# The final stage of a decoder layer merged into the last steps of its expert stage

### What is the reference?

```python
def stick_breaking(q, k, v, start, bias):       # sample: 512 cached keys and values, 8 heads of 64
    ...
    return jnp.einsum('bhqk,bkhd->bqhd', a, v.astype(jnp.float32))
def memory_attention(q, mem_k, mem_v):          # 256 memory rows, 4 heads of 128
    ...
    return jnp.einsum('bhlm,bmhd->blhd', p, mem_v.astype(jnp.float32))
def moe(x2d, ...):                              # 64 experts, 8 for each token
    ...
    yb = lax.map(expert_block, (row_tok.reshape(n_blocks, MOE_BLOCK), block_e))
    routed = jnp.zeros((T + 1, D)).at[row_tok].add(yb.reshape(n_rows, D) * row_w[:, None])[:T]
    ...
f = moe(h, ...)
y = layer_norm(DN_ALPHA * h + f, ln2_g, ln2_b)
```

### Which lines change?

The sample value products take four samples at a time, at chunks 18, 21, 24 and 27. The DRAM rows are set to zero during the merge phase. The final stage is gone as a phase: in the expert stage VectorE adds 22 loads of 128 rows (all rows with index 3 to 7, and two of tile 3) from a ring of six buffers as they land, TensorE takes indices 0 to 2 of tiles 0 to 2, and the norm goes over ScalarE (centre, square, scale), VectorE (gain) and GpSimd (shift).

```diff
+NRING = 6
+KPE = 3
+CHOICES = [(k, t) for k in range(TOPK - 1, KPE, -1) for t in range(NT)] + [(KPE, t) for t in (3, 0, 1, 2)] + [(k, NT - 1) for k in range(KPE - 1, -1, -1)]
+EARLY = len(CHOICES) - 1
...
-    K0, M0, V0, W0 = 5, 13, 18, 25
+    K0, M0, VALUES, PICKS = 5, 13, (18, 21, 24, 27), (20, 23, 26, 30)
...
             freed_in = [K0 + m for m in range(8)] + [M0 + m // 2 for m in range(8)] + \
-                       [V0 + m // 2 * 2 for m in range(8)] + [W0 + m // 2 for m in range(8)]
+                       [VALUES[m // 4] for m in range(12)]
...
             def values(i):
 
-                mem, b = divmod(2 * i, NB)
+                mem, g4 = divmod(i, 2)
                 n = 2 if mem else PG
                 pe.wait_ge(s["mem_ptc"], 1) if mem else pe.wait_ge(s["sb_a"], 1)
-                if i >= 2:
-                    pe.wait_ge(s["v_masked"], i // 2)
-                for o in range(2):
-                    m = 2 * NB + 2 * i + o
-                    pe.wait_ge(s_kv[m % 4], kv_total(m))
+                if i:
+                    pe.wait_ge(s["v_masked"], i)
+                for j in range(4):
+                    m = 2 * NB + 4 * i + j
+                    pe.wait_ge(s_kv[j], kv_total(m))
                 for p in range(n):
-                    for o in range(2):
-                        j, g4 = (b + o) % 4, b // 4
-                        w = pmt[:, p, 16 * g4:16 * g4 + 32] if mem else ad[:, p, 4 * g4:4 * g4 + 4, :].rearrange("p b h -> p (b h)")
-                        ins = nc.tensor.matmul(g.PS[32 * j:32 * j + 32, 7, :], w, KV[(2 * i + o) % 4][:, p, :],
-                                               start=p == 0, stop=p == n - 1)
-                ins.then_inc(s["v_used"], 2)
+                    w = pmt[:, p, 16 * g4:16 * g4 + 32] if mem else ad[:, p, 4 * g4:4 * g4 + 4, :].rearrange("p b h -> p (b h)")
+                    for j in range(4):
+                        ins = nc.tensor.matmul(g.PS[32 * j:32 * j + 32, 7, :], w, KV[j][:, p, :], start=p == 0, stop=p == n - 1)
+                ins.then_inc(s["v_used"], 4)
...
-                if V0 <= n < V0 + NB and (n - V0) % 2 == 0:
-                    values((n - V0) // 2)
-                if W0 <= n < W0 + NB // 2:
-                    values(NB // 2 + n - W0)
-                if n in (22, 26, 28, 30):
-                    pick((22, 26, 28, 30).index(n))
+                if n in VALUES:
+                    values(VALUES.index(n))
+                if n in PICKS:
+                    pick(PICKS.index(n))
...
+            def clear(n):
+                sp.dma_start(g.y_dram[n * 8 * P:(n + 1) * 8 * P, :].rearrange("(p j) d -> p j d", p=P),
+                             zero[:, :].unsqueeze(1).to_broadcast([P, 8, D])).then_inc(s_cleared, 16)
+
             load_branch_weights(sp, g, x, s_first)
+            sp.wait_ge(s_zero, 1)
+            clear(0)
+            clear(1)
+            sp.dma_start(g.y_dram[4 * 8 * P:T * TOPK, :], zero[0:NB * TOPK, :]).then_inc(s_cleared, 16)
             for i in range(2):
                 sp.wait_ge(s_mm, KC * (i + 1))
                 sp.dma_start(W[i][:, :, :], x["w_o"][i * 512:(i + 1) * 512, :].rearrange("(c p) n -> p c n", p=P)).then_inc(g.s_bw[i], 16)
+                clear(2 + i)
+            sp.wait_ge(s_cleared, 80)
...
+            nc.vector.memset(zero[:, :], 0.0).then_inc(s_zero, 1)
...
+        flat = lambda v: v.rearrange("p j k f -> p (j k f)").rearrange("p (s d) -> p s d", d=D)
+        ring = g.OT[:, :, :].rearrange("p c t -> p (c t)")[:, 0:NRING * D].rearrange("p (s d) -> p s d", d=D)
+        acc, late = hrow, [flat(WG[w][:, :, :, :]) for w in (1, 2, 3)]
+        spare = flat(WG[0][:, :, :, :])
+        srow, gain, shift = late[0][0:NB * TOPK, 3, :], late[1][:, 3, :], late[2][:, 3, :]
+        dgv = [xg[w][:, :, :].rearrange("p q c -> p (q c)").rearrange("p (i m) -> p i m", m=P) for w in (1, 2)]
+        dg = lambda k, t: dgv[(3 * k + t) // 6][:, (3 * k + t) % 6, :]
+        sw, swt = sb("sample_w", [NB, NB, TOPK]), sb("sample_wt", [NB * TOPK, NB])
+        tsum, tneg, tvar, trs = (sb(n, [P, NT]) for n in ("tile_sum", "tile_neg_mean", "tile_sq", "tile_rstd"))
+        ssum, sneg, svar, srs = (sb(n, [NB, 1]) for n in ("sample_sum", "sample_neg_mean", "sample_sq", "sample_rstd"))
+        choice = lambda k, t: g.y_dram[t * P * TOPK:(t + 1) * P * TOPK, :].rearrange("(p k) d -> p k d", k=TOPK)[:, k, :]
...
-            sp.wait_ge(s["y_done"], NE)
-            sp.sem_inc(s["o_y"], 1)
+
+            def ring_in(n, sems, used):
+                if n >= NRING:
+                    sp.wait_ge(used, n - NRING + 1)
+                k, t = CHOICES[n]
+                sp.dma_start(ring[:, n % NRING, :], choice(k, t)).then_inc(sems[n % NRING], 16)
+
+            def landed(e):
+                sp.wait_ge(s_y[e % 2], 16 * XG * (e // 2 + 1))
+
+            landed(NE - 6)
+            landed(NE - 5)
+            for n in range(4 * NT):
+                ring_in(n, s_ring, s["used"])
+            sp.wait_ge(s["gu_done"], NE - 2)
+            landed(NE - 3)
+            for t in range(NT - 1):
+                sp.dma_start(late[0][:, t, :], choice(2, t)).then_inc(s_late[2][t], 16)
+            landed(NE - 4)
+            for n in range(4 * NT, 5 * NT):
+                ring_in(n, s_ring, s["used"])
+            sp.wait_ge(s["gu_done"], NE)
+            sp.dma_start(gain, x["ln2_g"].partition_broadcast(P)).then_inc(s["norm_loaded"], 16)
+            sp.dma_start(shift, x["ln2_b"].partition_broadcast(P)).then_inc(s["norm_loaded"], 16)
+            landed(NE - 2)
+            for t in range(NT - 1):
+                sp.dma_start(late[1][:, t, :], choice(1, t)).then_inc(s_late[1][t], 16)
+            for n in range(5 * NT, EARLY):
+                ring_in(n, s_ring, s["used"])
             with sp.If(total > 0):
...
+            landed(NE - 1)
+            ring_in(EARLY, s_ring, s["used"])
+            for t in range(NT - 1):
+                sp.dma_start(late[2][:, t, :], choice(0, t)).then_inc(s_late[0][t], 16)
+                if t == 0:
+                    sp.dma_start(srow, g.y_dram[SEQ * TOPK:T * TOPK, :]).then_inc(s["sample_rows"], 16)
+            for p, t in enumerate((3, 0, 1, 2)):
+                if p == 3:
+                    sp.wait_ge(s["sample_out"], 1)
+                    sp.dma_start(y["y_sample"].rearrange("b o d -> (b o) d"), spare[0:NB, 1, :]).then_inc(s["stored"], 16)
+                sp.wait_ge(s["tile_out"], p + 1)
+                sp.dma_start(y["y_prompt"][0, t * P:(t + 1) * P, :], acc[:, t, :]).then_inc(s["stored"], 16)
+            sp.wait_ge(s["stored"], 16 * 5)
...
                 step(BODY - 1, u, last=u >= NW - 1)
-            for b in range(2):
-                pool.wait_ge(s_y[b], 16 * XG * NE // 2)
-            total = pool.value_load(g.over[0:1, NE:NE + 1], min_val=0, max_val=NOV)
             with pool.If(total > 0):
+                for b in range(2):
...
+            pool.wait_ge(s["norm_loaded"], 32)
+
+            def tile_shift(p, t):
+                pool.wait_ge(s["tile_gained"], p + 1)
+                pool.tensor_tensor(acc[:, t, :], acc[:, t, :], shift, ALU.add).then_inc(s["tile_out"], 1)
+
+            tile_shift(0, 3)
+            tile_shift(1, 0)
+            tile_shift(2, 1)
+            pool.wait_ge(s["sample_norm"], 1)
+            pool.tensor_tensor(spare[0:NB, 1, :], spare[0:NB, 1, :], gain[0:NB, :], ALU.mult).then_inc(s["sample_link"], 1)
+            pool.wait_ge(s["sample_link"], 1)
+            pool.tensor_tensor(spare[0:NB, 1, :], spare[0:NB, 1, :], shift[0:NB, :], ALU.add).then_inc(s["sample_out"], 1)
+            tile_shift(3, 2)
...
+            pe.wait_ge(s["sample_spread"], 1)
+            nc.tensor.transpose(g.PS[0:NB * TOPK, 7, 0:NB], sw[:, :, :].rearrange("p b k -> p (b k)"), g.ident[0:NB, 0:NB]).then_inc(s["sample_turned"], 1)
+
+            def late_products(k, t):
+                pe.wait_ge(s_late[k][t], 16)
+                for h in range(2):
+                    ins = nc.tensor.matmul(g.PS[:, 2 * t + h, :], dg(k, t), late[2 - k][:, t, h * 512:(h + 1) * 512], start=k == KPE - 1, stop=k == 0)
+                return ins
+
+            pe.wait_ge(s["diagonals"], KPE * (NT - 1))
+            for k in (2, 1):
+                for t in range(NT - 1):
+                    late_products(k, t)
+            pe.wait_ge(s["sample_w"], 1)
+            for h in range(2):
+                nc.tensor.matmul(g.PS[0:NB, 6 + h, :], g.ident[0:NB, 0:NB], g.ACC[0:NB, NT, h * 512:(h + 1) * 512], start=True, stop=False)
+            late_products(0, 0).then_inc(s["products"], 1)
+            pe.wait_ge(s["sample_rows"], 16)
+            for h in range(2):
+                ins = nc.tensor.matmul(g.PS[0:NB, 6 + h, :], swt[:, :], srow[:, h * 512:(h + 1) * 512], start=False, stop=True)
+            ins.then_inc(s["sample_products"], 1)
+            for t in range(1, NT - 1):
+                late_products(0, t).then_inc(s["products"], 1)
...
+            def diagonals(n0, n1):
```

(227 more changed lines are left out.)

3 lines of the change are left out of this document (added).

### What did one profiled run look like?

How to read it: one execution, slowest core, us unless ns; L and a number is a source line. 1 busy time by engine, 2 the same in 40 slices (tenths; PEclk the granted TensorE clock), 3 DMA queues, 4 the chain that set the end, 5 groups by cost and what they waited for, 6 DMA issues and landing times. The chain is left out here.

```text
span 1782.6 us, 30614 instructions
## 1 busy us (share of the span) xinstructions
PE 1671.9 (94%) x12419; PEld 1319.2 (74%) x12419; DVE 643.2 (36%) x1086; ACT 309.3 (17%) x599; POOL 560.5 (31%) x725
## 2 busy tenths in 40 slices
PE   7999999998869999998999988999999999999937
PEld 6887775556659999887864537888888888888823
DVE  1471003446536665270334663322222222222207
ACT  0000002434531221313000111111111111111111
POOL 3100000320013433000000023666666666666510
PEclk9999998999989999999999989999999999999969
DMA  6576434002010010333141526999999999999547
GB/s 214 186 240 213 142 94 172 12 13 72 24 59 13 13 37 1 72 104 142 66 162 50 226 91 218 372 381 381 390 383 387 388 378 380 375 379 380 226 163 308
DMA packets 110161, 352.38 MB, mean 198 GB/s; under 512 B 19165, under 2 KB 40813, under 8 KB 91004
## 3 DMA queue, kind: packets, MB, share of 16 engines
q1 hardware_dynamic: 87860, 303.48, 46.3%
q0 software_dynamic: 22224, 47.83, 7.8%
HBM read 333.49 MB, written 34.06 MB: 206 GB/s over the span
## 5 line engine op out<-in xcount | busy, mean ns | idle before, releaser
L2268 PE MATMUL PS<-w_gu,moe_xt 128*96 128x128 f32 x2048 | 384.0, 274 | 0.0
L2267 PE MATMUL PS<-moe_xt,w_gu 128*128 128x96 f32 x1920 | 348.3, 263 | 3.5 <-DVE moe_xt L2382 3.5
L2267 PEld LDWEIGHTS PS<-moe_xt,w_gu 128*128 128x128 f32 x1920 | 294.4, 193 | 3.6 <-issue 3.6
L2268 PEld LDWEIGHTS PS<-w_gu,moe_xt 128*96 128x96 f32 x2048 | 254.8, 165 | 0.0
L348 PE MATMUL PS<-XT,in_w 128*128 128x260 f32 x1024 | 230.2, 386 | 5.3 <-PEq L2585 5.3
L2190 POOL DMA_INDIRECT scratch_expert_rows<-moe_y,moe_scol x192 | 192.6, 1003 | 129.6 <-issue 53.9
L348 PEld LDWEIGHTS PS<-XT,in_w 128*128 128x128 f32 x1024 | 194.9, 192 | 39.3 <-issue 9.6
L2183 POOL DMA_INDIRECT rows<-scratch_h,gather_index x180 | 188.0, 1044 | 91.4 <-POOL gather_index L2176 52.7
L2281 PE MATMUL PS<-w_d,moe_ht 128*32 128x256 f32 x3072 | 179.0, 381 | 0.4 <-issue 0.4
L2388 DVE TENSOR_TENSOR moe_h<-moe_sg,PS 96x128 f32<-96x128 f32 x64 | 18.1, 283 | 349.1 <-ACT moe_sgt L2336 349.1
L2281 PEld LDWEIGHTS PS<-w_d,moe_ht 128*32 128x32 f32 x3072 | 93.6, 110 | 61.1 <-issue 0.5
(11 more groups left out here) (445 smaller groups left out, 2066.8 us busy)
## 6 DMA issues: line engine op xcount, KB each, us to landing
w_gu<-in_w_exp_gate SPq DMA_DIRECT2D x64, 1024.0 KB
w_gu<-in_w_exp_up SPq DMA_DIRECT2D x64, 1024.0 KB
w_d<-in_w_exp_down SPq DMA_DIRECT2D x64, 1024.0 KB, 7.2
in_w<-in_w_in SPq DMA_DIRECT2D x16, 1024.0 KB, 6.4
fin_row<-scratch_expert_rows SPq DMA_DIRECT2D x16, 1024.0 KB, 20.6
OT<-in_cache_sb_k SPq DMA_DIRECT2D x24, 256.0 KB, 3.6
OT<-in_cache_sb_v SPq DMA_DIRECT2D x24, 256.0 KB, 3.0
in_q_spread<-scratch_q POOLq DMA_DIRECT2D x16, 256.0 KB, 5.2
```

Of the source, the lines that this page charges most:

```text
L2267: nc.tensor.matmul(col_major, WG[w][:, j, k, P:2 * P], xt[b][:, k, :], start=first, stop=False)
L2268: nc.tensor.matmul(row_major, xt[b][:, k, :], WG[w][:, j, k, 0:P], start=False, stop=False)
```

### How fast was the old version?

| | before |
|---|---|
| median of 3 runs | 1782.39 us (1781.49 to 1783.05) |
| the profiled execution: its own time, its span | 1784.31 us, 1782.6 us |
| busy share of TensorE, VectorE, ScalarE, GpSimd | 94%, 36%, 17%, 31% |
| value products in the page (line 316) | from 156.2 to 251.0 us |
| last result rows copied by ScalarE | 1701.0 us |
| first load of the final stage | 1720.07 us |
| a GpSimd tensor operation on 128x1024 (line 1402), mean | 2452 ns |
| granted TensorE clock from 1702 to 1720 us | 0.62, then 0.50 |

### What happened to the run time?

Faster: a run takes 1.8% less time than it did.

The changed kernel takes 1750.75 us (median of 4 runs, 1749.61 to 1752.57) against 1782.72 us before (1781.49 to 1785.35): a ratio of 0.982, 95% interval 0.9803 to 0.9837, or 32 us less. The forecast was 1737 us.

The account below looks back on a forecast made before the run. The prediction took TensorE to bound the input projection, and scatter, barrier and reading 16 MB the end, where after the change loads bind more. 1782.4 - 9.5 - 36 gave about 1737 us, 8 times in 10 between 1726 and 1751.

Parts of the forecast that it names:

- The fours: Input projection, TensorE never idle: value products of four samples take the time of two, half of 22 us; counted as 9.5 us.
- The 1 or 2 us charged for waiting on four loads: Input projection: value calls wait for four loads instead of two, which may cost 1 or 2 us.
- The merge: Kernel's end: removing the barrier and most matmuls, with loads and additions beside the last experts, ends it at 1747, 36 us earlier.
- barrier and reading back: Kernel's end: bound by scatter, barrier and reading 16 MB, 82 us from ScalarE's last copy; the change removes the barrier.
- the way to a slower end that the forecast named: Zeroing 17 MB takes 46 us unhidden in the merge phase, additions delay last experts' gates 2 us: 1785 us; slower, chance 0.03.
- The loads: Kernel's end: some 9.75 MB start only after 1699 and take 26 us at 368 GB/s, to about 1725.
- The tail: Behind the last loads: ScalarE norms, 3 us a tile and 4 for the sample, gain, GpSimd's additions (2.45 us), store; end 1747.

### Why was the prediction right in direction and 14 us too low?

The kernel became 32.0 us faster (1782.72 to 1750.75), and the cause is two parts that add. With the sample value products in fours alone it took 1770.5 us, 12.4 us less; with the merged end alone 1764.4 us, 18.5 us less. The forecast of 1737 us had 9.5 us for the first and 36 us for the second. The second is the step that failed: the stretch from ScalarE's last copy to the end was put 17 us too short. The measured time lies inside the stated range of 1726 to 1751 us by a quarter of a microsecond, and that is in part luck, as the first part gave 2.9 us more than counted.

**The fours: mechanism right, a little undersized.** The forecast said that four samples side by side take the time of two, and that this time counts in full, as TensorE is never idle there. A call took 3.57 us for four samples where it took 3.56 for two, so the calls shrank from 21.6 to 10.8 us in all. The 1 or 2 us charged for waiting on four loads did not appear: the first products start as the chunk ahead ends. What the runs show beyond 10.8 us, some 1.6 us, is within the interval of that run (9.8 to 15.7 us) and is not assigned. The Trainium skill, TensorEngine Tiling (Array Packing), section Key Properties, says that different tiles of the array can execute weight loads and matmuls in parallel. This trace agrees, with four records that start within 0.02 us and the next four 0.43 us later.

**The merge: barrier and reading back are gone, as forecast.** From ScalarE's last copy of an expert's result to the end it was 81.6 us and is 62.4 us. The rows are read from 1661 us on, while the experts still run, and VectorE's additions did not hold up an expert: with the value products in pairs the last copy started at 1700.7 us with the merged end and at 1701.0 without it. The zeroing of 17 MB hid in the merge phase, an earlier phase of the kernel, whose products took 87.0 us in both kernels; the way to a slower end that the forecast named, 46 us of zeroing with nothing beside it and additions that hold up the last experts, did not occur.

**The merge: two terms were too small.** The forecast allowed 45.6 us from the last copy to the end (81.6 less 36), and it was 62.4.
- *The loads.* They were to be done 24 us after the last copy, from 9.75 MB at 368 GB/s. They were done 31 us after it, at about 1717. From 1684 to 1717 the DMA engines moved some 11.1 MB (11.8 us at 327, 16.2 us at 388 and 5 us at 198 GB/s): more bytes, at a mean of about 337 GB/s where 368 were counted. That bytes are the limit is shown by leaving out three loads of 1.57 MB together: last copy to end fell by 3.7 us, of which at most 0.7 us can be put down to a scatter that landed earlier. The slow issue of the scatter beside VectorE's additions is not the cause: with one input of the additions in PSUM the issue ended 3.3 us earlier and the end came 0.5 us earlier.
- *The tail.* From the last loads to the end the forecast had 22 us, and it was 31. ScalarE's norms took 19.0 us where 16 were counted (3.4 us a tile and 4.7 for the sample, not 3 and 4), though they began 3.5 us before the last loads were done. The larger part is GpSimd: its two operations for the sample group, 3.3 and 2.3 us, stand ahead of the last tile's, so that the last tile waits 4.6 us for GpSimd after VectorE is done with it; and GpSimd's drain, with which it closes the block, ends the program 4.3 us after the stores are through. With gain and shift on VectorE the kernel took 1740.95 us, 9.8 us less than the changed kernel; with one fill of 0.17 us given back to GpSimd at the end the time rose to 1746.6 us, and the drain again ended after the stores, by 4.5 us. So the barrier of the kernel before, in which the drain took 7.0 us, was removed, and 4.3 us of it came back at the end of the program because GpSimd got the last operation.

TensorE's clock had little part in this. After it stood idle from 1687.2 to 1691.4 the granted clock was 0.50 (1.2 GHz) from 1690 to 1696, and 12 records took 7.7 us where 0.44 us for each, as in the kernel before, would be 5.2. After a second pause, from 1699.0 to 1704.8, it was 0.50 again until 1708, and the 12 records that lie in the last chain took 7.8 us. But ScalarE, busy with the norm of another tile, waited only 0.9 us for the first tile that TensorE adds to.

Why the loads ran at only 277 GB/s from 1684 to 1690 is open: the scatter's small packets and the pace at which ring buffers come free both lie there, and no run separates them.

### What carries over to other kernels?

When a stage is merged to get rid of a barrier, ask what in the barrier took the time and where it goes: an engine's drain moves to the end of the program with that engine's last operation, so give the last operations to an engine whose drain is short, even if the work looks evenly split. When loads are moved under other work, count all bytes that stand in the queue at the moment the last ones are asked for, the early ones too. Where TensorE is the engine that is never idle, issue matrices that use a quarter of the array's columns four at a time.

### What did the runs show of the hardware that was not expected?

- GpSimd's drain at the end of a block in which it had issued scatters ended 7.0 us after its last operation, be that an addition of 2.3 us or a fill of 0.17 us, 39 us behind the last scatter. In the kernel before it took 7.0 us from the end of the wait for the last scatter to land. In the recurrent phase, where it issues no DMA, the drain (2.46 us) was over with its last operation of 2.36 us. In the routing phase it ended 1.7 us after the last gather, so the rule is not complete. In three blocks of the kernel before, with plain loads issued by GpSimd, it ended 5.7 to 5.8 us after the last of them.
- An addition of VectorE with both inputs in SBUF holds up the issue of GpSimd's indirect DMA, whose indices lie in SBUF too: 2.05 to 2.09 us in place of 0.98, in time with the additions (the one begun at 1683.79 ends at 1685.07, and the issue of 1683.88 ends 0.9 us later). With one input in PSUM it is 0.98 to 0.99 us. The Trainium skill, SBUF — State Buffer, section Who interferes with whom, says that a VectorE instruction with two SBUF inputs contends with a GpSimd instruction that reads SBUF, and that issue order decides who blocks. This trace agrees on the two inputs. Three issues at 1664.56 to 1668.16 beside three such additions took 0.98 to 1.03 us: each began within 0.2 us of the start or the end of an addition. With the three late loads left out, two issues begun 0.2 us before the end of an addition took 1.06 and 1.08 us, and one begun 0.05 us after the start of one took 0.98. Order would explain most of these, but no run tests that.
- The last rows of a scatter count as landed only 4.8 to 6.5 us after the end of its issue: 5.05 us in the changed kernel with the queues full (1690.71 to 1695.76), 6.5 us with the additions that read PSUM (1690.81 to 1697.27), and at most 4.8 us before with nothing else under way (1707.54 to 1712.3).
